# Zero-padded queries: attention scores as products over all 128 rows instead of 64

### What is the reference?

```
h = RMSNorm(x); [q|k|v|u] = h @ w_in                 # w_in 1024 x 2048
s = einsum("bnqhd,bnkhd->bnhqk", q, kb) * 64**-0.5    # scores
s = where(kvalid, s + bias, -1e30); pr = softmax(s)
attn = einsum("bnhqk,bnkhd->bnqhd", pr, vb)
pool = multiscale_pool(u)                             # trailing means, per-group map
x += RMSNorm([attn | pool] @ w_out)
x += RMSNorm(sqrelu(RMSNorm(x) @ w_ff1) @ w_ff2)      # 1024 -> 4096 -> 1024
x += RMSNorm(sigmoid(x @ w_ple_gate) * (p @ w_ple))
```

### What does the change do?

The scaled queries of the prompt move from `q_t` (both heads of a pair in one tile) to `q_pad`, which has one tile of 128 rows for each head: its 64 rows hold the queries, the other 64 are zero. The score products read all 128 rows of `q_pad` and of the pair's keys; the zero rows take the other head out of the sum. The sample's queries get a tile of their own, `q_own_s`. VectorE writes each pair of tiles by three instructions instead of one, and GpSimd sets `q_pad` to zero first.

```diff
-    q_t = at("q_t", [PAIRS, OWN], ("q", 0))
+    q_pad = at("q_pad", [PAIRS, 2, OWN_P], ("q", 0))
+    q_own_s = at("q_own_s", [PAIRS, OWN_S], ("q", 4 * PAIRS * 2 * OWN_P))
...
                 if j == 0:
-                    pe.wait_ge(q_put, 2)
+                    pe.wait_ge(q_put, 6)
                     pe.wait_ge(u_put, 1)
...
                 for n, (e, lo, hi) in enumerate(((0, 512, KEYS), (1, P, KEYS), (0, 0, 512), (1, 0, P))):
                     if n == 3:
                         pe.wait_ge(s_rest, j + 1)
-                    mm = pe.matmul(flat[:, SCORES[e] + lo:SCORES[e] + hi], q_t[rows(e), j, OWN_S:OWN], kt[rows(e), j, lo:hi], start=True, stop=True)
+                    mm = pe.matmul(flat[:, SCORES[e] + lo:SCORES[e] + hi], q_pad[:, j, e, :], kt[:, j, lo:hi], start=True, stop=True)
...
             dve.wait_ge(w_used, W_Q + PAIRS)
+            dve.wait_ge(q_zero, 1)
             own_rb = over_tiles(rb[:, C_OWN:C_OWN + OWN], 2)
             for i in range(2):
-                dve.scalar_tensor_tensor(out=two(q_t, i), in0=in_bank(i, 2), scalar=QSCALE, in1=own_rb, op0=ALU.mult, op1=ALU.mult)\
-                    .then_inc(q_put, 1)
+                q = in_bank(i, 2)
+                dve.scalar_tensor_tensor(out=two(q_own_s, i), in0=q[:, :, 0:OWN_S], scalar=QSCALE, in1=own_rb[:, :, 0:OWN_S],
+                                         op0=ALU.mult, op1=ALU.mult).then_inc(q_put, 1)
+                for e in range(2):
+                    dve.scalar_tensor_tensor(out=q_pad[rows(e), 2 * i:2 * i + 2, e, :], in0=q[rows(e), :, OWN_S:OWN], scalar=QSCALE,
+                                             in1=own_rb[rows(e), :, OWN_S:OWN], op0=ALU.mult, op1=ALU.mult).then_inc(q_put, 1)
...
+            pool.wait_ge(in_mm, 1)
+            pool.memset(q_pad[:, :, :, :], 0.0).then_inc(q_zero, 1)
+
             pool.wait_ge(qs_zero, 1)
-            pool.wait_ge(q_put, 2)
+            pool.wait_ge(q_put, 4)
             for e in range(2):
 
-                pool.tensor_copy(q_s[rows(e), :, OWN_S * e:OWN_S * (e + 1)], q_t[rows(e), :, 0:OWN_S]).then_inc(qs_put, 1)
+                pool.tensor_copy(q_s[rows(e), :, OWN_S * e:OWN_S * (e + 1)], q_own_s[rows(e), :, :]).then_inc(qs_put, 1)
```

More of the change, by code:

```diff
@@ L271, in build @@
         k_out, v_out, u_out, y_out = sem("k_out"), sem("v_out"), sem("u_out"), sem("y_out")
-        const_made, qs_zero, bias_s_zero = sem("const_made"), sem("qs_zero"), sem("bias_s_zero")
+        const_made, q_zero, qs_zero, bias_s_zero = sem("const_made"), sem("q_zero"), sem("qs_zero"), sem("bias_s_zero")
         wv_first_high = sem("wv_first_high")
```

### Where does the old version spend its time?

One profiled execution on the slowest core, in us unless ns is written; L12 is line 12 of the kernel. 1 busy time (PEld: TensorE's weight loads), 2 busy tenths in 40 slices (PEclk: granted clock), 3 DMA queues, 4 the chain that ended last, 5 costly groups with the idle time before them and its releaser, 6 DMA issues.

```text
span 262.6 us, 4856 instructions; the slowest of 8 cores (260.7 to 262.6 us)
## 1 busy us (share of the span) xinstructions
PE 255.4 (97%) x2095; PEld 242.5 (92%) x2095; DVE 86.0 (33%) x187; ACT 66.8 (25%) x129; POOL 25.4 (10%) x41
## 2 busy tenths in 40 slices
PE   6999999999999999999999999999999999999992
PEld 6788889999989988999999999999999999999981
DVE  1689772015643515019133000000000000026554
ACT  3697262013333353422012000000000000014141
POOL 3055000002900000200700000000000000000000
PEclk9999999999999999999999999999999999999999
DMA  6999599777444719999999999999999995000002
GB/s 135 261 328 306 179 326 295 258 246 215 128 132 155 245 31 286 296 341 341 325 336 340 314 298 341 349 329 349 344 301 298 351 323 231 2 0 2 0 0 82
DMA packets 21956, 61.87 MB, mean 236 GB/s; under 512 B 4112, under 2 KB 6672, under 8 KB 21680
## 3 DMA queue, kind: packets, MB, share of 16 engines
q1 hardware_dynamic: 21648, 61.41, 72.0%
q10 hardware_dynamic: 288, 0.16, 0.2%
HBM read 60.30 MB, written 1.26 MB: 234 GB/s over the span
## 4 chain that ended last, share of the span: by engine, by line
PE 94%; DMA 2%; DVE 1%; ACT 1%; issue 0%; SPq 0%; DVEq 0%; ACTq 0%
PE ps L682 33%; PE ps L808 22%; PE ps L559 6%; PE ps L463 4%; PE ps L465 4%; PE ps L464 4%; PE ps L522 3%; PE ps L526 3%; PE ps L529 3%; PE ps L588 2%; PE ps L618 2%; PE ps L603 2%; DMA x_raw<-x_t 2%; PE ps L742 1%; PE ps L747 1%; PE ps L484 1%
## 5 line engine op out<-in xcount | busy, mean ns | idle before, releaser
L682 PE MATMUL ps<-xg,w_raw 128*128 128x132 f32 x592 | 70.5, 276 | 0.0
L682 PEld LDWEIGHTS ps<-xg,w_raw 128*128 128x128 f32 x592 | 68.5, 190 | 0.0
L808 PE MATMUL ps<-hid,w_raw 128*128 128x132 f32 x512 | 61.2, 276 | 0.0
L808 PEld LDWEIGHTS ps<-hid,w_raw 128*128 128x128 f32 x512 | 59.3, 190 | 0.0
L1212 DVE SCALAR_TENSOR_TENSOR hr<-ps,rf 128x264 f32<-128x264 f32 x16 | 6.7, 431 | 73.0 <-PE ps L682 72.5
L980 ACT ACTIVATE hid<-hr 128x264 f32<-128x264 f32 x16 | 6.6, 423 | 74.9 <-DVE hr L1212 74.9
L463 PE MATMUL ps<-xs,w_part 128*128 128x336 f32 x64 | 21.2, 331 | 0.0
L465 PE MATMUL ps<-xs,w_part 128*128 128x336 f32 x64 | 20.2, 316 | 0.0
L464 PE MATMUL ps<-xs,w_part 128*128 128x336 f32 x64 | 20.2, 316 | 0.0
L559 PE MATMUL ps<-xg_own,w_raw 128*128 128x132 f32 (+1 forms) x128 | 16.3, 289 | 0.0
L559 PEld LDWEIGHTS ps<-xg_own,w_raw 128*128 128x128 f32 x128 | 16.2, 190 | 0.0
(11 more groups left out here) (141 smaller groups left out, 268.4 us busy)
## 6 DMA issues: line engine op xcount, KB each, us to landing
w_raw<-w_stream SPq DMA_DIRECT2D x94, 512.0 KB, 16.2
bias<-bias_p SPq DMA_DIRECT2D x8, 320.0 KB, 3.6
x_raw<-x_t SPq DMA_DIRECT2D x6, 346.0 KB, 10.4
v_raw<-w_stream SPq DMA_DIRECT2D x3, 512.0 KB, 9.8
kc<-cache_k SPq DMA_DIRECT2D x1, 1024.0 KB, 8.9
vc<-cache_v SPq DMA_DIRECT2D x1, 1024.0 KB, 11.7
xa<-x_t SPq DMA_DIRECT2D x1, 528.0 KB, 16.0
v_raw<-w_stream SPq DMA_DIRECT2D x2, 256.0 KB, 4.8
```

The lines of the kernel that those rows point to most:

```text
L682: mm = pe.matmul(out, w[:, k, :], right(k), start=(first and k == ks[0]), stop=(last and k == ks[-1]), skip_group_check=shared)
L808: mm = pe.matmul(out_at(1, m), w[:, k, :], hid[:, KT * c + k, :], start=(opens and k == 0), stop=(closes and k == KT - 1), skip_group_chec ...
```

### How long did it take before?

| what | value |
|---|---|
| time, median of 3 runs | 264.09 us (263.61 to 285.92) |
| the profiled execution | 264.7 us, span 262.6 us (core 3, slowest of 260.7 to 262.6) |
| TensorE busy (PE) | 255.4 us, 97% of the span |
| VectorE, ScalarE, GpSimd busy | 33%, 25%, 10% |
| chain that ended last | TensorE 94% of it; the score products (L588) 2% |
| DMA | 61.87 MB, mean 236 GB/s |

### Faster or slower?

Change in run time: +1.3%.

| | before | changed kernel |
|---|---|---|
| ratio (undisturbed executions) | 1 | 1.0126, 95% interval 1.0064 to 1.0189 |
| undisturbed executions | 263.61, 264.09, 264.48 us | 267.80, 267.82 us |
| median of all six | 275.2 us | 289.49 us |

The changed kernel is slower by about 3.3 us (1.26% of 264). The listed executions alone lie 3.7 us apart (267.8 against 264.09, a quotient of 1.014), which the interval also holds. Four of the six executions of the changed kernel and three of the six of the old one had cores at a lower granted clock, which set the time, so the ratio goes by the others, called undisturbed, and not by the two medians.

What follows compares the result with a forecast made beforehand. TensorE was taken to bound the score stretch. Four blocks add 3.7 to 4.1 us, gaps give back 0 to 0.6, writes and zeroing cost nothing: from 264.09 to 267.6 us, range 266.2 to 269.0.

Steps and rivals of the forecast that it cites:

- The stretch is bound by TensorE: Prompt's score blocks, 64 to 99.5 us: TensorE sets the pace, so whatever a block takes more moves the end.
- The two heads run side by side, and the change ends that: Score blocks: 64-row products of two heads overlap at about half the serial time; with all rows they go in turn.
- A serial block takes about 2.2 us: Each of four score blocks goes from 1.28 to about 2.2 us, adding 3.7 to 4.1 us in all.
- The gaps around a block give back up to 0.6 us: Short TensorE gaps before and behind the score blocks may partly go, saving 0 to 0.6 us in all.
- The extra writes and the zeroing cost nothing: Six VectorE query instructions instead of two, and GpSimd zeroing, end long before 64 us and add no time.
- The weight loads stay hidden: Score blocks: loads hide behind products; otherwise 0.19 us for each of 32, 273.5 us; slower by over 2% given 0.09.
- the base of 264.09 us: Whole kernel: the old kernel's time, from which the forecast of 267.6 us, 1.3% above, was counted.
- The change's own term: Four score blocks: 3.7 to 4.1 us more, less 0 to 0.6 us from gaps; about 3.5 us net.
- The products of the two heads alternate: Score blocks before the change: the two heads' products take turns, listed with their side-by-side run; no separate size given.

### Why was the prediction right in its cause, and where it missed?

The main cause: before, the score products of a pair's two heads use different halves of the 128 rows and run at the same time, so eight records over 2560 columns take 1.28 us. Over all 128 rows they run one after the other and take 2.08 to 2.27 us. Over the four blocks and their edges (from the start of the product ahead of a block to the second start behind it) that is 3.33 us, and the kernel is 1.26% slower (interval 0.64 to 1.89%), 3.3 us.

1. *The stretch is bound by TensorE, so what a block takes more the end shows.* Right. TensorE is busy for all of 80 to 115 us in the changed kernel as well, and the 3.33 us that the trace finds around the blocks come out again at the end: from the first block to the end of the span it took 198.5 us before and 201.9 us after.
2. *The two heads run side by side, and the change ends that.* Right. With 64-row products on the padded queries the kernel took the old time (ratio 1.0014), with 128-row products and nothing else changed 1.0129, and with the 64-row products of both heads in the same rows 1.0181. It is the shared rows, not the 128 rows. The Trainium skill, TensorEngine Tiling (Array Packing), section Key Properties, says that different tiles can load and multiply in parallel; the trace agrees: the second head's first product starts 0.007 us after the first head's (64.159 and 64.152).
3. *A serial block takes about 2.2 us, 0.9 to 1.0 us more.* Right for three blocks of four: 0.80, 0.90, 0.90 and 0.99 us more, 3.59 us in all, a little under the 3.7 to 4.1 that was said. The first block is the short one, since no change of mode stands ahead of it. Mode means here how a record divides TensorE, as the trace writes it: `128*128` for all rows, `64*128` for half of them, `128*64` for half of the columns. The pitch between two records of 512 columns is 0.43 us, where 0.435 was estimated.
4. *The gaps around a block give back up to 0.6 us.* Right in range: 0.26 us, the rest of the way from 3.59 to 3.33. Of it 0.09 us lie ahead of the first block and the rest behind the blocks; ahead of the other three the gap stayed at 0.20 us. But the term hid how much the rows' mode costs at the edges. Counted from the start of the last product ahead of a block to the second start behind it, the four blocks took 6.97 us before, 11.27 us with the 64-row products of both heads in the same rows, and 10.30 us after the change. So the change loses 4.30 us of side-by-side running and saves 0.97 us at the edges. The same section of the Trainium skill, Key Properties in TensorEngine Tiling (Array Packing), states that "Mode switching requires drain"; the trace agrees where the mode changes: 0.25 us against 0.15 from the key product ahead, and 0.20 against 0.03 to the one behind. The weight loads show it too. Into a block of another mode the first load starts only with its matmul, at 64.15 us; into one of the same mode it starts 0.15 us ahead of it, at 62.82 against 62.97 (PEld before, core 3, then after, core 1):

```profile
64.15 0.52 PEld L588 LDWEIGHTS ps<-kt,q_t 64*128 64x128 f32 x6 [0.21 <-issue]
...
62.82 0.56 PEld L589 LDWEIGHTS ps<-kt,q_pad 128*128 128x128 f32 x4
```

5. *The extra writes and the zeroing cost nothing.* Right: ratio 1.0014, interval 0.9976 to 1.0052, with all of them kept.
6. *The weight loads stay hidden.* Right, though on the loads' own row the changed kernel shows idle time. On core 1 (all loads of the scores, then the matmuls; and what the idle time waited for):

```profile
L589 PEld LDWEIGHTS ps<-kt,q_pad x32: 186/190/192, 62.8 to 101.5; 128*128 128x128 f32 x32
...
  issue: 4.3, 19
```

   The 4.3 us (1.7 before) are the load unit at rest, mostly 0.24 us at a time while records of 512 columns stream 0.43 us apart; the matmuls of the line have no idle time ahead of them. The loads of 0.19 us do not show beside short records either: inside a block two records of 128 columns start 0.11 us apart, a quarter of 0.43.
7. *The time: 264.09 us before and about 3.5 us more make 267.6 us, between 266.2 and 269.0.* This is the step that failed, and its term is the base of 264.09 us. Measured beside the change, the old kernel itself had a median of 275.2 us over six executions, three of them at 285.9 to 286.2 us, and the changed kernel one of 289.49 us, four of them at 289.4 to 298.1 us, above the range. In each of these four the slowest core had a granted clock of 0.87 to 0.90 (core 5 of the profile: 0.894 and 287.3 us, beside core 1 with 1.000 and 264.9 us), and the sum had no term for that. The change alone does not bring it about, as the old kernel has it too; what does was not looked into and stays open. The change's own term held: 3.3 us where 3.5 was said, and the two other executions took 267.80 and 267.82 us.
8. *The products of the two heads alternate, and so run side by side.* The "alternate" was no part of the cause. With both products of the first head ahead of the second's, the block took 1.29 us and the kernel the same time (ratio 0.9977, interval 0.9945 to 1.0009).

### What carries over to other kernels?

Products that use half of the rows look wasteful, but two of them in different halves run at once. Padding them to full rows with zeros keeps the answer and gives up the second product: here 2560 columns went from 1.28 to about 2.2 us. In a trace, look for records of one block whose starts lie closer together than their columns need, and count the columns of each half of the rows, not of the whole block. A change of the rows' mode costs at the edges (0.2 to 0.4 us a block here), so a short block of half-row products amid full-row ones might lose what it gains; no run here tried one.

### What did the runs show that was not expected?

- The two halves of the rows behave as independent lines. With both products of the first head put ahead of the second's in the source, a product of one started 0.31 us ahead of a product of the other that stands before it in the source (63.537 and 63.849 us). The Trainium skill, TensorE: Matmul & The Clock Gate, section Packing small matmuls, has matmuls start strictly in program order. The starts in this trace are not in the source's order, and the measurement decides, as far as the compiled order is that of the source.
- The first record of a block behind a change of mode delays the next by 0.21 us instead of 0.11 us for 128 columns, and the product behind a 64-row block starts 0.20 us after the last record, against 0.03 us behind a 128-row one. Behind the weighing of the values, which fills half of the columns and so is another mode as well (`128*64`), the first record takes 0.21 us in both the 128-row kernel and the 64-row one; there only the end of the block differs.
